# Two trunk layers on one core: 44 matmuls into an unread bank at each FFN entry

### What is the reference?

```python
D_MODEL, SEQ, DEC_SEQ, DEPTH = 1024, 128, 1024, 2
D_FF = 2816
def _swiglu(h, w_in, w_out):
    g, u = jnp.split(h @ w_in, 2, axis=-1)
    return (jax.nn.silu(g) * u) @ w_out
...
for i in range(DEPTH):                      # once for xc (128 tokens), once for xs (1024 tokens)
    h = _modulate(_rms_norm(x, norm1_g[i]), sh1, sc1)
    out = _chunk_mlp(h, ...) if i == 0 else _mla_attend(...)
    x = x + g1 * out
    h = _modulate(_rms_norm(x, norm2_g[i]), sh2, sc2)
    x = x + g2 * _swiglu(h, f_w_in[i], f_w_out[i])
```

### What does the change do?

In `b_first_jobs`, behind the two waits for free sets and ahead of the loop over the eight tiles, TensorE issues 44 matmuls. Each loads 128x128 of the first weight unit and multiplies it with 128x384 of the same unit, into bank 2 of the first set. Nothing reads that bank before it is written anew. The function runs once for each FFN, so the program has 88 matmuls more. No semaphore is added or moved.

```diff
@@ -1121,6 +1121,9 @@
         ps = [self.open()]
         self.eng.wait_ge(k.freed[J.odd(1)], J.half(1))
         ps.append(k.sets[J.odd(1)])
+        for _ in range(44):
+            self.nc.tensor.matmul(ps[0][:, 2, 0:CH], k.first[0][:, 0, 0:P], k.first[0][:, 0, P:P + CH],
+                                  start=True, stop=True)
         for n in range(DT + 2):
             for u in range(2):
                 m = n - 2 * u
```

### What does the profiler show before the change?

One profiled execution on the slowest core, in us unless ns is written; L12 is line 12 of the kernel. 1 busy time (PEld: TensorE's weight loads), 2 busy tenths in 40 slices (PEclk: granted clock), 3 DMA queues, 4 the chain that ended last, 5 costly groups with the idle time before them and its releaser, 6 DMA issues.

```text
span 3298.6 us, 51539 instructions
## 1 busy us (share of the span) xinstructions
PE 3116.9 (94%) x18145; PEld 3010.5 (91%) x18145; DVE 2303.5 (70%) x3938; ACT 1263.3 (38%) x2148; POOL 583.8 (18%) x509
## 2 busy tenths in 40 slices
PE   7999999997999999999899899999989999999997
PEld 4999999997999999999899789989879999999996
DVE  8765887888776776777755576666677667777674
ACT  4433211113544332333442474564744433333234
POOL 3100000002210232333210100000041203233232
PEclk8999999999999999999999999999989999999998
DMA  6444333331334312221112210100013332221221
GB/s 225 134 148 148 120 118 98 111 109 33 121 121 127 108 52 64 76 68 59 45 29 99 77 45 20 34 28 28 14 51 122 121 121 81 72 70 57 64 64 64
DMA packets 377563, 276.06 MB, mean 84 GB/s; under 512 B 19374, under 2 KB 338140, under 8 KB 377452
## 3 DMA queue, kind: packets, MB, share of 16 engines
q1 hardware_dynamic: 366508, 232.73, 23.0%
q0 software_dynamic: 10944, 41.85, 3.7%
HBM read 253.12 MB, written 21.40 MB: 83 GB/s over the span
## 4 chain that ended last, share of the span: by engine, by line
PE 68%; DVE 16%; issue 7%; ACT 4%; DMA 3%; SPq 1%; POOL 0%; DVEq 0%; ACTq 0%; POOLq 0%
PE set L757 20%; PE set L1113 9%; PE set L1114 9%; PE set L1115 9%; PE set L1230 8%; PE set L1392 3%; PE set L1404 3%; DMA oraw<-in_f_w_out 2%; DVE sw L2648 2%; PE turned L972 2%; DVE pa L2860 2%; DVE tmp L2685 1%; DVE x L2455 1%; ACT pr L1536 1%; DVE soft L3286 1%
## 5 line engine op out<-in xcount | busy, mean ns | idle before, releaser
L3400 POOL TENSOR_TENSOR wsum<-graw 128x512 f32<-128x512 f32 x220 | 314.9, 1436 | 878.2 <-DVE sw L2648 671.3
L1113 PE MATMUL set<-hs,sw 128*128 128x384 f32 x1232 | 412.7, 335 | 4.5 <-DVE tmp L2665 4.3
L1115 PE MATMUL set<-hs,sw 128*128 128x384 f32 x1232 | 412.3, 335 | 0.0
L1114 PE MATMUL set<-hs,sw 128*128 128x384 f32 x1232 | 412.2, 335 | 0.0
L1536 ACT ACTIVATE whi<-wraw 128x512 fp32r<-128x512 f32 (+1 forms) x331 | 230.7, 713 | 457.0 <-PE set L1115 226.6
L1230 PE MATMUL set<-gah,sw 128*128 128x384 f32 x1280 | 290.3, 341 | 29.3 <-DVE x L2703 25.4
L2556 DVE TENSOR_TENSOR wlo<-wraw,whi 128x512 fp32r<-128x512 f32 x256 | 197.8, 789 | 111.8 <-ACT whi L1536 107.8
L1230 PEld LDWEIGHTS set<-gah,sw 128*128 128x128 f32 x1280 | 227.0, 188 | 41.4 <-DVE x L2703 31.8
L1536 ACT ACTIVATE tmp<-set 128x384 f32<-128x384 f32 (+1 forms) x171 | 108.6, 635 | 363.4 <-PE set L757 254.9
L2703 DVE SCALAR_TENSOR_TENSOR x<-set,mod,x 128x768 f32<-128x768 f32 x160 | 160.6, 1013 | 117.9 <-PE set L1230 117.9
L1536 ACT ACTIVATE sw<-wsum 128x512 fp32r<-128x512 f32 x220 | 135.7, 626 | 266.5 <-PE set L1230 167.3
(11 more groups left out here) (292 smaller groups left out, 7362.8 us busy)
## 6 DMA issues: line engine op xcount, KB each, us to landing
wraw<-in_f_w_in SPq DMA_DIRECT2D x176, 256.0 KB, 3.0
graw<-in_f_w_in SPq DMA_DIRECT2D x176, 256.0 KB, 3.6
adu<-in_ada_w SPq DMA_DIRECT2D x48, 512.0 KB, 5.9
wraw<-in_f_w_out SPq DMA_DIRECT2D x88, 256.0 KB, 2.9
oraw<-in_f_w_out SPq DMA_DIRECT2D x88, 256.0 KB, 3.2
wraw<-in_a_w_in SPq DMA_DIRECT2D x64, 256.0 KB, 3.1
v_scratch<-vst POOLq DMA_DIRECT2D x16, 576.0 KB, 3.0
vld<-v_scratch POOLq DMA_DIRECT2D x16, 576.0 KB, 4.3
```

Source lines behind the costliest of these rows:

```text
L1113: mm(out, wh, mh, start=start, stop=False, skip_group_check=onto)
L1114: mm(out, wh, ml, start=False, stop=False, skip_group_check=onto)
L1115: return mm(out, wl, mh, start=False, stop=stop, skip_group_check=onto)
L3400: g.tensor_tensor(k.wsum[:, (parity + j) % 2, :], a, b, op).then_inc(k.ws_made, 1)
```

### How fast was the old version?

| | |
|---|---|
| time, median of 3 | 3295.4 us (3294.83 to 3302.76) |
| the profiled execution: its time, its span | 3300.18 us, 3298.6 us |
| mean granted TensorE clock | 0.975 of full speed |
| PE busy | 3116.9 us, 94% of the span, 18145 matmuls |
| DVE / ACT / POOL busy | 2303.5 us (70%) / 1263.3 us (38%) / 583.8 us (18%) |
| chain that ended last, by engine | PE 68%, DVE 16%, issue 7%, ACT 4%, DMA 3% |

### What happened to the run time?

New time over old: 1.0036, so close to no change.

The kernel with the change takes 3308.71 us (median of 7, 3302.49 to 3312.85) against 3295.40 us (median of 7): 13.3 us more between the medians. The ratio estimated from all runs is 1.0036 with a 95% interval of 1.0024 to 1.0048, in microseconds 7.9 to 15.8; the quotient of the medians, 1.0040, lies in it. In the experiments too the ratio is the estimate from all runs.

What follows compares the result with a forecast made beforehand. The prediction took TensorE's ready products behind the free-set wait as the path: 15.5 us for two entries, less 0.5 us of slack, so 3295.4 + 15.0 = 3310.4 us, between 3305 and 3313.

Steps and rivals of the forecast that it cites:

- The place: At both FFN entries: the 44 matmuls stand behind the second free-set wait, so the 8.9 us idle time stays.
- The size: At each FFN entry: 44 matmuls at the full-clock pitch of 0.176 us take 7.7 us; two entries give 15.5 us.
- The clock: After the gap: about eleven extra matmuls run at 1.2 GHz in place of products; the sum stays 44 full-clock pitches.
- No slack behind: Behind the entries: TensorE waits of 3.6 and 4.3 us could absorb some loss; only 0.5 us was taken off.
- What else is pushed back: Behind the entry: the second third's mean square, VectorE's next reciprocal and the weight splits follow TensorE and are pushed back.

### Why was the prediction right?

The kernel became slower by 13.3 us (7.9 to 15.8), 3308.7 us where 3310.4 us were forecast, because at both FFN entries the 44 matmuls stand behind the wait that ends TensorE's idle time and ahead of products that are ready. They lengthen the entries by 15.0 us together and fill none of the gap. Whether the loss is more than 0.3% the times leave open (0.24% to 0.48%); the 15.0 us of the entries, 0.46%, say that it is.

- **The place.** The forecast was that the idle time of 8.9 us is ended by VectorE's last addition onto x, which frees the second set, so that matmuls behind that wait come too late to fill it. The trace after shows it: the idle time is still there (8.81 us) and the 44 follow it. With the same 88 matmuls ahead of the two waits the kernel took 3295.2 us against 3296.4 us of before, no difference that can be measured. So the matmuls are free in the gap and cost their time behind it; the place is the cause. That run also wrote a bank of the other set, but the bank isn't what costs: at the full clock the 44 took 7.79 us into that bank, and 8.09 us into the bank of the change when they were moved behind the mean square of the second third.
- **The size.** The forecast took the pitch (from the start of one matmul to the start of the next) at the full clock, 0.176 us, times 44, 7.7 us an entry. Measured from VectorE's addition to the next unit's first product, the entries are 7.73 and 7.27 us longer. With 88 matmuls in place of 44 they are 30.3 us longer together, and the kernel 29.4 us slower: the price is a price for each matmul. The Trainium skill, "TensorE: Matmul & The Clock Gate", section "Back-to-back issue gap", gives N / 2.4 + 2.5 ns as the gap of an isolated matmul at the higher clock, and says that for a stream of weight loads and matmuls this under-counts at small N and over-counts at large N. Worked out for N = 384 it is an estimate of 162.5 ns; the trace before has 2.11 us for twelve, 176 ns, more than that, and the measurement decides.
- **The clock.** After the gap TensorE runs at the lower of its two levels, 1.2 GHz: the granted clock is 0.70 over the first whole stretch of 5 us at the second entry before, and 0.63 over the stretch at the first entry after. The forecast was that about eleven extra matmuls now pay for this and that the sum stays at 44 full pitches. So it was at the first entry: the 44 took 9.42 us instead of 7.79 us in the gap, 1.63 us more, and the products behind them ran at the full pitch from the first. At the second entry the kernel before had paid more, with twelve products at the lower clock where the first entry had nine: 1.85 us against 1.41 us. The 44 pay 1.5 us at either entry, and so the second grew by 7.27 us and not by 7.7.
- **No slack behind.** The forecast took off 0.5 us for waits that might shrink, of 7.9 us in two waits behind the entry that could have. The two waits are unchanged (4.2 and 3.7 us after, 4.3 and 3.6 before). That the entries grew by just the 15.0 us forecast is luck: the half microsecond that is missing from 15.5 us lies in the clock at the second entry and not in a wait. In the times 0.5 us can't be told from zero: single executions differ by several microseconds in code that the change doesn't touch, as by 4.7 us ahead of the first entry in the two profiles.
- **What else is pushed back.** The forecast also named the mean square of the second third and VectorE's work behind it. With the 44 moved behind that mean square, VectorE's reciprocal started on time and the kernel still took 3312.7 us against 3296.4 us. So this push is real (in the kernel after the reciprocal waits 7.13 us) but it isn't what costs. TensorE has no pause right behind the entry (in the kernel before it is busy for all of the 10 us from 820 to 830 us), and what is put into it there comes on top.

### What carries over to other kernels?

Matmuls meant to fill an idle time have to stand ahead of the wait that ends it in the engine's own program, and need a target that is free there. The releaser beside the idle time in the timeline tells which wait that is, and a placement that looks earlier than "the inputs" may still lie behind the wait for the output buffer. Even in the right place, look at what the next work will wait for: here the gain from the clock ended where the faster products met the engine that feeds them. And where single executions differ by as much as the effect, measure a stretch between two marks that the change encloses, not the span.

### What did the runs show of the hardware?

In the kernel with the 44 matmuls in the gap, 1.15 us of idle time was left and the granted clock stayed at 1.00, where in the kernel before the first nine and twelve products behind the 8.9 us gap ran at the lower level, which cost 1.41 and 1.85 us. But the full clock saved only 0.55 and 0.99 us at the two entries, since the weight loads of later products then waited 0.68 and 0.44 us for VectorE's low parts at the first entry, and that of the next unit 0.37 us for ScalarE: at the lower clock TensorE had been slow just where its inputs were late too.
